# A two-layer decoder step on eight cores: the gated MLP's value projections moved into the attention steps, in memory lent by x; a prologue by chunks

### What is the reference?

```python
def block(x, c, pos, kv_cache, conv_prev, w_ada, b_ada, g1, g2, w_in, gm_gain, gm_ws, gm_bs,
          sinks, w_out, w_gate, w_up, conv_w, conv_b, w_down):
    mod = jax.nn.silu(c) @ w_ada + b_ada
    sh1, sc1, gt1, sh2, sc2, gt2 = [m[:, None, :] for m in jnp.split(mod, 6, axis=-1)]
    h = rms_norm(x, g1) * (1 + sc1) + sh1
    z = h @ w_in
    q, k, v, gu, gv = jnp.split(z, [...], axis=-1)
    ...
    u = jax.nn.gelu(gu)
    gvn = rms_norm(jax.nn.gelu(gv), gm_gain)
    gm = chunk_spatial_gate(u, gvn, gm_ws, gm_bs)
    mix = jnp.concatenate([attn.astype(x.dtype), gm], axis=-1) @ w_out
    x = x + gt1 * mix
    h2 = rms_norm(x, g2) * (1 + sc2) + sh2
    f, conv_state = conv_ffn(h2, conv_prev, w_gate, w_up, conv_w, conv_b, w_down)
    x = x + gt2 * f
```

### Which lines change?

- The first 16 ada slabs come in the order 8, 0, 9, 1, ..., so that each pair gives scale and shift of two chunks of x. x comes in four DMAs by channels (four chunks each) where it came by columns; squares and means are taken chunk by chunk beside the first four ada slabs, and the norm is applied two chunks at a time, each pair as soon as its ada slabs are added.
- In each attention pass, every step from the fourth on also holds one block of the `gv` projection on TensorE, its gelu on ScalarE and its sum of squares on VectorE. The separate `gv` stage is gone.
- The memory for that (the `gv` results, gain, mixing weights and two more slab buffers, `away`) is taken from chunks 3 to 15 of `xT`. In layer 0 these chunks are read again from the input; at the end of layer 0 they are written to DRAM (`x_keep`) and in layer 1 read back from there, in two DMAs, the second after the last spatial product.
- `u` and the spatial products come straight after attention, the spatial products three heads behind `u` (one before), and `oa` follows them, directly ahead of `og`. The ada slabs of layer 0 that stood beside `gv` and `u` stand beside `u` (4) and `oa` (12).

```diff
+AWAY = 3
...
+
+FIRST = [j + k for j in range(8) for k in (8, 0)]
...
 def slab_list():
 
-    out = [("ada", 0, j) for j in list(range(8, 16)) + list(range(0, 8))]
+    out = [("ada", 0, j) for j in FIRST]
     for l in range(2):
         rest = [("ada", 0, j) for j in range(16, 48)] if l == 0 else []
         for p in range(2):
-            out += [("kv", l, p), ("q", l, p, 0), ("q", l, p, 1)]
+            out += [("kv", l, p), ("q", l, p, 0), ("q", l, p, 1), ("gv", l, p, 0), ("gv", l, p, 1)]
             out += rest[8 * p:8 * p + 8]
-        out += [("oa", l, j) for j in range(4)]
-        for ps in range(2):
-            out += [("gv", l, ps, 0), ("gv", l, ps, 1)]
-            out += rest[16 + 4 * ps:20 + 4 * ps]
         for i in range(4):
-            out += [("u", l, i)] + rest[24 + 2 * i:26 + 2 * i]
+            out += [("u", l, i)] + rest[16 + i:17 + i]
+        for j in range(4):
+            out += [("oa", l, j)] + rest[20 + 3 * j:23 + 3 * j]
...
+            inside[NS:NS + FAR] = [s] * FAR
+        elif key in [("kv", 0, 0), ("kv", 1, 0)]:
+            inside[NS + FAR:] = [s] * FAR
+        elif SLAB["gu", l, 2] <= s < SLAB["dn", l, 10, 0]:
+            homes = range(NS + FAR)
+        elif SLAB["kv", l, 0] < s < SLAB["u", l, 0]:
+            homes = list(range(NS)) + [NS + FAR, NS + FAR + 1]
...
-            q = min(range(allowed), key=lambda i: -1 if inside[i] is None else noted["order", inside[i]])
+            q = min(homes, key=lambda i: -1 if inside[i] is None else noted["order", inside[i]])
...
+    def place_away(name, off, shape, dt=F32):
+        size = int(np.prod(shape[1:])) * (4 if dt == F32 else 2)
+        assert off + size <= (NCH - AWAY) * XW * 4
+        return nc.alloc_sbuf_tensor_at(name, list(shape), dt, offset=x_at + AWAY * XW * 4 + off)
+
+    ring += [place_away("away%d" % i, 8192 * i, [128, 4096], BF16) for i in range(FAR)]
...
     def pool_slab(s):
         if before[s] is not None:
             pool.wait_ge(*(at(*noted["done", before[s]]) if noted is not None else at("ada_mm", 0)))
+        if home[s] >= NS + FAR and before[s] == SLAB["kv", 1, 0]:
+            pool.wait_ge(*at("x_kept", 2))
         pool.dma_start(out=ring[home[s]][:, :], in_=w_all[s]).then_inc(T.sem("slab%d_in" % home[s]), 16)
...
+        FREE = 6
+        turns = [(c4, n) for c4 in range(4) for n in range(nt)]
...
+            sp.dma_start(out=x0[:, :, :], in_=x0_d).then_inc(*up("x0_in", None, 16))
+            for c4 in range(4):
+                sp.dma_start(out=xT[:, 4 * c4:4 * c4 + 4, :], in_=x_d[:, 4 * c4:4 * c4 + 4, :]).then_inc(
+                    *up("x_in%d" % c4, None, 16))
...
+
+        def act_square(i):
+            c4, n = turns[i]
+            a, b = TILES[nm][n]
+            if n == 0:
+                act.wait_ge(*at("x_in%d" % c4))
+            if i >= 2:
+                act.wait_ge(*at("nrm_mm", (nm, turns[i - 2][1], turns[i - 2][0])))
+            act.activation(out=sq[i % 2][:, :, 0:b - a], in_=x_cols(nm, n, c4), func=AF.Square).then_inc(
+                *up("nrm_sq", (nm, n, c4)))
+
+        def pe_mean(i):
+            c4, n = turns[i]
+            a, b = TILES[nm][n]
+            q = 4 + n
+            pe.wait_ge(*at("nrm_sq", (nm, n, c4)))
+            for j in range(4):
+                ins = pe.matmul(bank[q][:, 0:b - a], mean, sq[i % 2][:, j, 0:b - a], start=(c4 == 0 and j == 0),
+                                stop=(c4 == 3 and j == 3))
+            ins.then_inc(*up("nrm_mm", (nm, n, c4)))
+            at_bank["nrm", nm, n] = q
+            busy[q] = ("nrm_sqrt", (nm, n))
+
+
+        def dve_pair(k):
+            ch, last = 2 * k, k == 7
+            dve.wait_ge(*at("ada_add", (0, k)))
+            dve.scalar_tensor_tensor(out=A5[:, 0, ch:ch + 2, :], in0=modT[:, 0, 16 + ch:18 + ch, :], scalar=1.0,
+                                     in1=tab("g", ch, ch + 2).unsqueeze(2).to_broadcast([128, 2, 5]), op0=ALU.add,
+                                     op1=ALU.mult).then_inc(*up("gain2", k))
+            for n in range(nt):
                 a, b = TILES[nm][n]
-                sp.dma_start(out=xT[:, :, xc(a):xc(b)], in_=x_d[:, :, hc(a):hc(b)]).then_inc(*up("x_in%d" % n, None, 16))
+                w, end = b - a, b == PC + SG
+                p = w - SG if end else w
+                i = nt * k + n
+                if i >= 2:
+                    dve.wait_ge(*at("h_act", mark(i - 2)))
+                    dve.wait_ge(*at("h_dve", mark(i - 2)))
+                t = tn[i % 2]
+                src = x0[:, ch:ch + 2, :] if a < X0 else xT[:, ch:ch + 2, xc(a):xc(b)]
+                if k == 0:
+                    dve.wait_ge(*at("nrm_rs", (nm, n)))
+                dve.tensor_tensor(out=t[:, 0:2, 0:w], in0=src, in1=rs[n][:, 0:w].unsqueeze(1).to_broadcast([128, 2, w]),
+                                  op=ALU.mult).then_inc(*up("nrm_t", (nm, n, k)))
+                dve.wait_ge(*at("nrm_t", (nm, n, k)))
+                if n == 0:
+                    dve.wait_ge(*at("gain2", k))
+                ins = dve.tensor_scalar(out=hT[:, ch + 1, hc(a):hc(a) + p], in0=t[:, 1, 0:p], scalar1=A5[:, 0, ch + 1, 0:1],
+                                        scalar2=modT[:, 0, ch + 1, 0:1], op0=ALU.mult, op1=ALU.add)
+                if end:
+                    dve.tensor_tensor(out=t[:, 0:2, p:w], in0=t[:, 0:2, p:w], in1=A5[:, 0, ch:ch + 2, 1:5],
+                                      op=ALU.mult).then_inc(*up("nrm_ts", (nm, k)))
+                    dve.wait_ge(*at("nrm_ts", (nm, k)))
+                    ins = dve.tensor_tensor(out=hT[:, ch:ch + 2, hc(PC):hc(PC) + SG], in0=t[:, 0:2, p:w],
+                                            in1=modT[:, 0, ch:ch + 2, 1:5], op=ALU.add)
+                ins.then_inc(*up("h_dve", mark(i)))
+
+        def act_pair(k):
+            ch = 2 * k
+            act.wait_ge(*at("gain2", k))
+            for n in range(nt):
+                a, b = TILES[nm][n]
+                p = b - a - SG if b == PC + SG else b - a
+                i = nt * k + n
+                act.wait_ge(*at("nrm_t", (nm, n, k)))
+                act.activation(out=hT[:, ch, hc(a):hc(a) + p], in_=tn[i % 2][:, 0, 0:p], func=AF.Identity,
+                               bias=modT[:, 0, ch, 0:1], scale=A5[:, 0, ch, 0:1]).then_inc(*up("h_act", mark(i)))
+
+        def mark(i):
+            k, n = divmod(i, nt)
+            return (nm, n, 3) if k == 7 else (nm, n, ("pair", k))
 
         def pe_side():
             pe.wait_ge(*at("scT"))
             pe.wait_ge(*at("tableb_in"))
-            for k, (_, _, j) in enumerate(first):
+            around[0] = 4
+            for k, j in enumerate(FIRST):
                 pe_ada(0, j)
-                if k in (3, 6, 9, 12):
-                    norm_pe(nm, (k - 3) // 3)
+                if k < 4:
+                    for n in range(nt):
+                        pe_mean(nt * k + n)
+            around[0] = 8
 
         def act_side():
             act.wait_ge(*at("table_in"))
             act.activation(out=scT[:, :, :].rearrange("p c n -> p (c n)"), in_=tab("cT"), func=AF.Silu).then_inc(*up("scT"))
...
+            act.wait_ge(*at("x0_in"))
+            for i in range(4 * nt):
+                act_square(i)
             for n in range(nt):
-                norm_act_stats(nm, n, [("x_in%d" % n, None)])
-                if n:
-                    norm_act_root(nm, n - 1)
-            norm_act_root(nm, nt - 1)
-            for n in range(nt):
-                norm_act_apply(nm, n, [])
+                norm_act_root(nm, n)
+            for k in range(8):
+                act_pair(k)
...
-            for k, (_, _, j) in enumerate(first):
+            for j in FIRST[:FREE]:
                 dve_ada(0, j)
-                if k in (3, 6, 9, 12):
-                    norm_dve_root(nm, (k - 3) // 3)
-            dve_gain(0, 0)
             for n in range(nt):
-                norm_dve_apply(nm, n, [])
+                norm_dve_root(nm, n)
+            for k in range(8):
+                for j in FIRST[max(2 * k, FREE):2 * k + 2]:
+                    dve_ada(0, j)
+                dve_pair(k)
 
         def pool_side():
             pool.dma_start(out=tableb[:, :], in_=tableb_d).then_inc(*up("tableb_in", None, 16))
-            for key in first:
-                pool_slab(SLAB[key])
+            for j in FIRST:
+                pool_slab(SLAB["ada", 0, j])
 
         sp_side(), pe_side(), act_side(), dve_side(), pool_side()
...
+    ACTA = 29440
+
+    def mixing_memory(l):
+        groups = list(range(LAYER[l]["kb"], 11)) + ["s"]
+        NG = len(groups)
+        off = [8192 * FAR]
+
+        def mem(name, shape, dt=F32):
+            size = int(np.prod(shape[1:])) * (4 if dt == F32 else 2)
+            t = place_away("%s_%d" % (name, l), off[0], shape, dt)
+            off[0] += -(-size // 32) * 32
+            return t
+
+        M = dict(groups=groups, NG=NG, ggf=mem("ggf", [128, 1024]), ggs=mem("ggs", [SG, 1024]), gain=mem("gain_t", [128, 1024]),
```

(244 more changed lines are left out.)

133 lines of the change are left out of this document (25 added, 108 removed).

### Where does the old version spend its time?

The page is one execution under the profiler, slowest core; times in us unless marked ns, Lnnn a source line. Parts: engine busy times, 40 slices in busy tenths (PEclk is TensorE's granted clock), DMA queues, the critical chain, the costliest instruction groups (busy, mean ns, idle before and its releaser), DMA issues.

```text
span 3628.6 us, 60111 instructions; the slowest of 8 cores (3610.6 to 3628.6 us)
## 1 busy us (share of the span) xinstructions
PE 3202.1 (88%) x22372; PEld 1933.6 (53%) x22372; DVE 1817.2 (50%) x4175; ACT 813.2 (22%) x1847; POOL 148.9 (4%) x285
## 2 busy tenths in 40 slices
PE   0388889995999999999997678899789999999995
PEld 0144444553666666666664334455456666666663
DVE  0355553226455555555555564532545555555556
ACT  0434320104111111111112353211331111111114
POOL 0000000000000000000000000000000000000000
PEclk9676879988999999999999778799899999999997
DMA  9944537843856556666654101133333433443422
GB/s 188 179 69 65 84 59 112 144 77 62 140 103 119 106 103 118 117 114 110 115 101 76 28 13 29 36 70 72 66 71 72 81 71 70 76 88 71 80 51 94
DMA packets 58699, 317.11 MB, mean 87 GB/s; under 512 B 5384, under 2 KB 22056, under 8 KB 23600
## 3 DMA queue, kind: packets, MB, share of 16 engines
q0 software_dynamic: 40208, 286.64, 44.4%
q1 hardware_dynamic: 18208, 26.61, 2.5%
HBM read 589.36 MB, written 12.57 MB: 166 GB/s over the span
## 4 chain that ended last, share of the span: by engine, by line
PE 79%; DVE 9%; issue 3%; another core or an unknown queue 3%; ACT 3%; DMA 2%; DVEq 0%; ACTq 0%; POOL 0%; POOLq 0%; SPq 0%
PE P L1435 18%; PE P L1422 18%; PE P L1402 18%; PE P L1059 6%; PE P L1193 4%; PE P L1151 3%; DVE tn L349 2%; PE P L527 2%; PE P L253 2%; DVE st L924 2%; PE P L559 2%; DMA ring<-w_all 1%; DVE Pr L949 1%; PE P L614 1%
## 5 line engine op out<-in xcount | busy, mean ns | idle before, releaser
L1027 DVE SCALAR_TENSOR_TENSOR xT<-P,modT,xT 128x343 f32<-128x343 f32 (+5 forms) x1248 | 740.6, 595 | 591.5 <-PE P L1402 427.5
L1422 PE MATMUL P<-hT,ring 128*128 128x345 bf16 (+3 forms) x3072 | 510.1, 320 | 20.9 <-ACT hT L385 20.9
L1435 PE MATMUL P<-hT,ring 128*128 128x343 bf16 (+3 forms) x3072 | 503.3, 318 | 0.0
L1402 PE MATMUL P<-gT,ring 128*128 128x343 bf16 (+4 forms) x2688 | 474.6, 322 | 26.1 <-DVE sacc L1031 16.3
L1466 ACT ACTIVATE c<-P,table_s 128x343 f32<-128x343 f32 (+4 forms) x264 | 172.4, 654 | 1227.7 <-PE P L1422 1227.7
L1422 PEld LDWEIGHTS P<-hT,ring 128*128 128x128 bf16 x3072 | 299.5, 98 | 195.9 <-issue 23.7
L1435 PEld LDWEIGHTS P<-hT,ring 128*128 128x128 bf16 x3072 | 299.8, 98 | 174.7
L1402 PEld LDWEIGHTS P<-gT,ring 128*128 128x128 bf16 x2688 | 263.7, 98 | 189.6 <-issue 32.5
L1519 DVE TENSOR_TENSOR gT<-c,P 128x343 bf16<-128x343 f32 (+4 forms) x264 | 141.2, 535 | 386.5 <-PE P L1435 354.2
L1402 PE MATMUL P<-gT,far 128*128 128x343 bf16 (+4 forms) x1536 | 265.9, 315 | 0.0
L232 POOL DMA_DIRECT2D ring<-w_all x216 | 114.3, 531 | 2796.0 <-PE P L1435 828.1
(11 more groups left out here) (180 smaller groups left out, 3019.4 us busy)
## 6 DMA issues: line engine op xcount, KB each, us to landing
ring<-w_all POOLq DMA_DIRECT2D x216, 1024.0 KB, 10.5
far<-w_all POOLq DMA_DIRECT2D x56, 1024.0 KB, 12.6
xT<-x SPq DMA_DIRECT2D x2, 3096.0 KB, 81.9
y<-xT SPq DMA_DIRECT2D x8, 686.0 KB, 4.2
xT<-x SPq DMA_DIRECT2D x1, 3088.0 KB, 65.9
y<-xT SPq DMA_DIRECT2D x4, 684.0 KB, 3.9
x<-x SPq DMA_DIRECT2D x1, 1024.0 KB, 64.8
wraw<-wsT SPq DMA_DIRECT2D x2, 512.0 KB, 4.5
```

Of the source, the lines that this page charges most:

```text
L1027: ins = dve.scalar_tensor_tensor(out=xT[:, m, xc(a):xc(a) + p], in0=bank[b][:, 0:p], scalar=modT[:, l, gate + m, 0:1], in1=xT[:, m, xc(a): ...
L1402: ins = pe.matmul(bank[b][:, 0:z - a], v[:, k, (m % 8) * 128:(m % 8 + 1) * 128], gT[g % 2][:, k, fw(a):fw(z)], start=(k == 0), stop=(k == 3))
L1422: ins = pe.matmul(bank[b][:, 0:z - a + 2], v[:, k, :], hT[:, k, hc(a) - 2:hc(z)], start=(k == 0), stop=(k == NCH - 1))
L1435: ins = pe.matmul(bank[b][:, 0:z - a], v[:, 16 + k, :], hT[:, k, hc(a):hc(z)], start=(k == 0), stop=(k == NCH - 1))
```

### How long did it take before?

| | |
|---|---|
| time, median of 3 (us) | 3623.92 (3621.12 to 3625.75) |
| the profiled execution's own time (us) | 3629.68 |
| its span on the slowest core (us) | 3628.6 |
| spans of the eight cores (us) | 3610.6 to 3628.6 |
| TensorE matmul busy | 3202.1 us (88%) |
| VectorE busy | 1817.2 us (50%) |
| ScalarE busy | 813.2 us (22%) |
| DMA, mean | 87 GB/s |

### Faster or slower?

The kernel now needs 3.0% less time.

The changed kernel took 3517.55 us (median of 3) against 3623.92: a ratio of 0.9704, 95% interval 0.9682 to 0.9726, about 106 us faster.

A forecast was written before the change was run, and what follows sets the result against it. A chain through VectorE and ScalarE was taken to pace the attention steps, leaving TensorE room for gv. 3624 less 151 (gv stage), plus 85 (steps and waits), less 14 (prologue) gave 3544 us, range 3490 to 3600.

The forecast's parts named there:

- TensorE is neither full nor fast in the steps: Attention steps: TensorE busy about 62 of 80 us in layer 1, 103.5 of 125 in layer 0, at clocks 0.68 to 0.79.
- The steps grow by 45 us in layer 0 and 30 in layer 1: Attention steps of both layers: estimated growth from taking in the gv matmuls, 45 us in layer 0, 30 in layer 1.
- 10 us for waits on the returning x chunks and for gelu and exponentials alternating: Charge of 10 us for waits on x chunks read back and for ScalarE alternating gelu and exponentials.
- The prologue saves about 14 us: Prologue's end, 35 us with a 17.3 us norm wait: applying the norm pair by pair saves about 14 us.
- x complete before the fifth ada slab: Prologue: x must now be complete before the fifth ada slab, so the saving is less than the whole wait.
- The sum: Whole kernel: 3624 - 151 + 85 - 14 = 3544 us.

### Why was the prediction right, and where its terms were not?

The main cause: the attention steps had room on TensorE for the whole gv projection, and gv moved into it. (gv is the value projection of the gated MLP, 42 blocks of 16 matmuls; a step is one turn of the attention loop; ada slabs are the weights of the shifts, scales and gates; oa is attention's part of the output projection.) With the gv blocks taken out of the steps again, all else left as changed, the kernel took 1.0019 (1.0003 to 1.0035) of the time before; with them in the steps, 0.9704. The 114 us between the two are the whole gain of 106 and a little more: the new order of stages and the new prologue gave nothing in sum by themselves.

- **TensorE is neither full nor fast in the steps, so gv fits if the denser stream is granted nearly the full clock, which was expected in part.** Right, and too careful. A pass of layer 1 was 115.1 us long with TensorE busy 93.1 us at a granted clock of 0.76; busy time times clock makes 70.8 us at full speed. A gv stage by itself took 37.0 us at 0.94, or 34.8. The sum is 105.6 us, and the changed pass shows 116.33 x 0.92 = 107.0 us. So the same work was done, at a mean nearer the higher of the clock's two levels (2.4 GHz). Where 42 blocks of 16 equal matmuls were added to the steps of the kernel before, with no work for any other engine, the four passes grew by 3 us in all on a core that kept its clock, and the clock rose from 0.70-0.76 to 0.95-0.96. The Trainium skill, "TensorE: Matmul & The Clock Gate", section "What's actually happening", says that the chip sets this clock by how busy the array has lately been; the runs agree, with 0.76 in the thin steps and 0.96 in the filled ones. On six other cores, though, one of the four filled passes was granted only 0.79 to 0.80 and took some 20 us longer, so the kernel as a whole became 15 us slower.
- **The steps grow by 45 us in layer 0 and 30 in layer 1.** They grew by 37 and 22 us. The size was near, the reason was wrong: I charged it to the clock. With the gelu of the gv blocks replaced by a copy, so that ScalarE keeps one table, the kernel took 0.9620 of the time before in place of 0.9704, 30 us less, and the passes of layer 1 fell from 128.0 and 126.6 to 118.7 and 116.7 us. With VectorE's squares left out they stayed at 128.4 and 126.7 us and the time at 0.9718. In the mean of the eight cores the copy took back 36 of 56 us of growth, so about two thirds of it are the two table loads of 1283 ns in each step; of the rest about half is a wait of 11.6 us for one weight slab at the head of layer 0's first pass, and some 9 us stay open. The Trainium skill, "ScalarE activation tables: per-element evaluation and per-set limits", section "What a function is on this engine", puts two functions of different sets one load of 1283 ns apart; the trace agrees, with 1283 ns for each of the 17 loads of gelu and exponential in a pass of layer 1.
- **10 us for waits on the returning x chunks and for gelu and exponentials alternating.** Mis-sized on one side and misplaced on the other. The alternation cost the steps 36 us, 30 of them at the end. No wait of TensorE on the returned x stands in the trace; what it waits for is weights, 33.0 us in layer 0's oa stage, where three ada slabs behind each oa slab hold all four buffers, so the next oa slab's load of about 8 us is exposed. With one ada slab after each tile these waits fell on one core from 26.0 to 13.2 us and the stage from 108.1 to 94.8 us, with DMA then full (share 1.01).
- **The prologue saves about 14 us.** It saved 35. I priced only the wait ahead of the first key matmuls, 17.3 us; behind it lay another of 13.0 us for the first rotated keys, since VectorE was still applying the norm. I also held that x complete before the fifth ada slab would cost something: the fifth slab started without a wait, and the new prologue waits for little but slabs, at a DMA share of 1.00. With the old prologue put back the first query projection started 51 us later and the later stages kept their lengths. That is more than 35, because that run's prologue was also some 15 us longer than the one of the kernel before; x came in two tensors there, but that this is the reason isn't shown.
- **The sum.** 3544 us were forecast, 3518 measured. By the spans of the two traces the gain was 114 us, 34 more than the 80 forecast: the prologue gave 21 more, the steps grew by 16 less, the stages of keys and values became 8 shorter (about 4 of these only since the traced core of the kernel before ran one of them at a clock of 0.81), and the 10 charged apart for waits fell away, the alternation being part of the steps. Against this stands that the rest of the mixing (oa, gv, u and og) shrank by 129 and not by gv's 151. So the near hit is in part luck: terms mis-sized both ways. The two layers differ (58 and 20 us) mostly because layer 0 paid 11.6 + 33.0 us for slabs that layer 1, with no ada slabs in its stream, didn't.

The rest of the mixing shrank by 129 us, where gv's 151.5 less the 33.0 of slab waits would give 118.5. Of the other 10 us, 8 lie in layer 1, where u took 81.5 us in place of 85.9, og 92.2 in place of 94.9 and oa 57.4 in place of 58.3; why isn't shown.

### What carries over to other kernels?

A stage whose engine is busy four fifths of the time at a granted clock of 0.76 has more room than its busy share shows: multiply busy time by clock, add the work that is to move in, and compare with the length of the stage. Price the rest of the moved block too, its activation above all: a function from another table that alternates with one already in a loop cost two loads in each turn, here about two thirds of all that the steps grew by. And when slabs are moved along, look at which of them hold the buffers while the next one is wanted.

### What was not expected of the hardware?

146 us of matmuls (42 blocks of 3.48 us, a tenth of the 34.8 us above) added to steps that looked 81% busy cost 3 us on a core that kept its clock: the shown busy time of 93.1 us in a pass had in it about 22 us that was only slow clock.

Filled steps can also lose clock. With the added matmuls the second pass of layer 0 took 135.1 us at 0.95 on one core and about 154.5 us at 0.80 on six others. In 40 us of it TensorE was busy throughout on cores 0 and 5 alike, at 1.00 on the one and 0.81 on the other, so 0.81 is not a mean over idle time there. The lower clock came to pairs of cores (2 and 3, 4 and 5, 6 and 7, but not 0 and 1), and in other runs to other pairs and stages, in layer 0's first pass of the kernel before too; what triggers it stays open.
